# Pooling input in a buffer of its own, and VectorE's work spread over more slots of the MLP

**Profile.** How to read it: one execution, slowest core, us unless ns; L and a number is a source line. 1 busy time by engine, 2 the same in 40 slices (tenths; PEclk the granted TensorE clock), 3 DMA queues, 4 the chain that set the end, 5 groups by cost and what they waited for, 6 DMA issues and landing times.

```text
span 3685.7 us, 54328 instructions; the slowest of 8 cores (3657.5 to 3685.7 us)
## 1 busy us (share of the span) xinstructions
PE 3462.5 (94%) x17797; PEld 1614.5 (44%) x18126; DVE 2425.5 (66%) x3059; ACT 1521.2 (41%) x2958; POOL 1372.0 (37%) x798
## 2 busy tenths in 40 slices
PE   6997999999999999999999999999999999999993
PEld 2333444444444444444444444444444444444432
DVE  1643748667685948677585848587676859586652
ACT  2423425253443526263544426252534435262421
POOL 0212242534343353434333443425343433535231
PEclk9977999999999999999999999999999999999997
DMA  9999865565655464557656464655656464647647
GB/s 246 219 223 195 158 198 165 183 195 181 197 176 191 157 224 160 203 162 199 211 184 206 151 221 152 221 165 183 194 180 197 159 207 156 225 134 230 211 146 250
DMA packets 298429, 701.62 MB, mean 190 GB/s; under 512 B 205070, under 2 KB 205710, under 8 KB 234784
## 3 DMA queue, kind: packets, MB, share of 16 engines
q1 hardware_dynamic: 296236, 673.98, 57.4%
q0 software_dynamic: 1920, 24.15, 5.2%
HBM read 626.60 MB, written 65.85 MB: 188 GB/s over the span
## 4 chain that ended last, share of the span: by engine, by line
PE 76%; DVE 9%; DMA 8%; issue 4%; SPq 1%; ACT 1%; POOL 0%; DVEq 0%; POOLq 0%; ACTq 0%
PE ps L385 75%; DVE sb_nbuf L1061 2%; DVE sb_G L1057 2%; DMA sb_G<-w_ada_r 1%; DVE sb_xres L1065 1%; DMA sb_ring<-wff_b 1%; DVE sb_SM L1057 1%; DMA sb_ring<-win_b 1%; DMA sb_G<-w_out_r 1%; DMA sb_catT<-sb_nbuf 1%; DMA sb_G<-xp 1%; DVE sb_nbuf L1057 1%; DMA rows_s<-sb_rows 1%; ACT sb_G L758 1%; DMA sb_G<-sb_nbuf 1%
## 5 line engine op out<-in xcount | busy, mean ns | idle before, releaser
L385 PE MATMUL ps<-sb_ring,sb_G 128*128 128x512 bf16 (+2 forms) x5149 | 1180.3, 383 | 27.0 <-ACT sb_G L758 10.2
L385 PE MATMUL ps<-sb_h,sb_ring 128*128 128x512 bf16 (+1 forms) x4268 | 929.9, 371 | 40.1 <-DMA sb_ring<-wff_b 33.1
L385 PEld LDWEIGHTS ps<-sb_ring,sb_G 128*128 128x128 bf16 (+2 forms) x5248 | 512.6, 99 | 638.2 <-issue 52.9
L385 PEld LDWEIGHTS ps<-sb_h,sb_ring 128*128 128x128 bf16 x4352 | 409.4, 100 | 507.7 <-issue 43.0
L1485 POOL TENSOR_TENSOR sb_xres<-sb_xres,sb_TS 128x512 f32<-128x512 f32 x260 | 349.8, 1356 | 706.9 <-DVE sb_TS L1057 706.8
L385 PE MATMUL ps<-sb_G,sb_ring 128*128 128x512 bf16 (+1 forms) x2656 | 564.5, 371 | 11.8 <-ACT sb_TS L758 6.1
L758 ACT ACTIVATE sb_G<-ps,sb_vecs 128x512 bf16<-128x512 f32 (+1 forms) x544 | 360.2, 663 | 494.1 <-PE ps L385 491.8
L385 PE MATMUL ps<-sb_ring,sb_catT 128*128 128x512 bf16 (+1 forms) x2047 | 457.7, 383 | 4.0 <-DMA sb_ring<-wout_b 1.9
L1057 DVE TENSOR_TENSOR sb_G<-sb_G 128x512 bf16<-128x512 bf16 (+1 forms) x544 | 327.2, 622 | 143.7 <-ACT sb_G L758 139.4
L1485 POOL TENSOR_TENSOR sb_nbuf<-sb_nbuf,sb_eall 128x1024 bf16<-128x1024 bf16 (+1 forms) x68 | 131.9, 1940 | 761.8 <-DVE sb_nbuf L1057 761.8
L1057 DVE TENSOR_TENSOR sb_TS<-ps,sb_rows 128x512 f32<-128x512 f32 x260 | 173.8, 687 | 362.4 <-PE ps L385 358.1
(11 more groups left out here) (134 smaller groups left out, 3133.4 us busy)
## 6 DMA issues: line engine op xcount, KB each, us to landing
sb_ring<-wff_b SPq DMA_DIRECT2D x272, 1024.0 KB, 5.5
sb_ring<-win_b SPq DMA_DIRECT2D x112, 1024.0 KB, 5.5
sb_ring<-wout_b SPq DMA_DIRECT2D x64, 1024.0 KB, 5.5
sb_xres<-xp SPq DMA_DIRECT2D x64, 512.0 KB, 9.4
y_p<-sb_xres SPq DMA_DIRECT2D x64, 512.0 KB, 5.1
sb_G<-xp SPq DMA_DIRECT2D x60, 512.0 KB, 7.5
sb_G<-w_ada_r SPq DMA_DIRECT2D x16, 1024.0 KB, 22.5
wff_b<-w_ff_r POOLq DMA_DIRECT2D x16, 1024.0 KB, 17.3
```

Source lines behind the costliest of these rows:

```text
L385: return e.matmul(out, lhsT=lhsT, rhs=rhs, start=(k == 0), stop=(k == n - 1))
```

**Old kernel.**

| | before |
|---|---|
| time, median of 3 runs | 3685.75 us (3682.41 to 3694.02) |
| span of the profiled execution, slowest core (6) | 3685.7 us |
| spans of the 8 cores | 3657.5 to 3685.7 us |
| mean granted TensorE clock, by core | 0.969 to 0.976 |
| PE busy | 3462.5 us (94%) |
| DVE (VectorE) busy | 2425.5 us (66%) |
| ACT (ScalarE) busy | 1521.2 us (41%) |
| POOL (GpSimd) busy | 1372.0 us (37%) |
| chain that ended last | PE 76%, DVE 9%, DMA 8%, issue 4% |
| one tile of the steady loop | 214 us, PE busy 208.2 to 210.0 us of it |

**Computes.**

```python
def pool_mixer(u, hist, pos0, pool_w, pool_b, pool_scale):
    full = jnp.concatenate([hist, u], axis=1)               # 15 rows of history
    cs = cumsum(full)                                       # with a leading zero
    for g, w in enumerate((2, 4, 8, 16)):                   # 4 groups of 256 channels
        means.append((end[..., lo:hi] - start) / cnt)       # trailing mean over w tokens
    pooled = stack(means) - u
    out = einsum(pooled, pool_w) + pool_b
    return out * pool_scale, full[:, -15:]

def trunk_layer(x, c, ...):
    h = rms_norm(x, norm_mix_w) * (1 + sc1) + sh1
    u, z, xbc, dt_raw = split(h @ w_in)
    ya = pool_mixer(u, ...)
    yb = ssd_mixer(z, xbc, dt_raw, ...)     # conv of width 4, chunked scan, gate, grouped norm
    x = x + g1 * (concat([ya, yb]) @ w_out)
    h = rms_norm(x, norm_ffn_w) * (1 + sc2) + sh2
    f = square(relu(h @ w_ff1 + b_ff1)) @ w_ff2 + b_ff2
    return x + g2 * f
# y = rms_norm(x, final_norm_w)
```

**Patch.**

`U` gets a buffer of its own (the space comes from the scratch of the software DMA queue, set to 8192). ReLU 23 no longer waits for the pooling; instead the writers of `U` wait for the previous tile's pooling. VectorE's nine pieces of pooling groups 2 and 3 move from slots 0, 1, 2, 4, ..., 14 to slots 2, 6, 11, ..., 39; the 32 squares from slots 1 to 32 (one each) to slots 1 to 42 (three in every four); the four final scalings of tile i-1 from slots 24 to 30 to slots 36, 38, 41 and 43. In SyncE's order the stores of tile i-1 and the loads into its residual buffers come one weight load later each. At the start one load is no longer behind the first tile's pooling.

```diff
 FF2_SLOTS = (4, 10, 16, 22)
-FIN_SLOTS = (24, 26, 28, 30)
+FIN_SLOTS = (36, 38, 41, 43)
 B2_SLOTS = (32, 35, 38, 41)
-WIN_SLOTS = {0: (2, 0), 1: (2, 1), 2: (2, 2), 4: (2, 3), 6: (3, 0), 8: (3, 1), 10: (3, 2), 12: (3, 3), 14: (3, 4)}
+WIN_SLOTS = {2: (2, 0), 6: (2, 1), 11: (2, 2), 16: (2, 3), 20: (3, 0), 25: (3, 1), 30: (3, 2), 34: (3, 3), 39: (3, 4)}
+SQ_AT = [m + 1 + m // 3 for m in range(32)]
...
-    nc = bass.Bass("TRN2", target_bir_lowering=False)
+    nc = bass.Bass("TRN2", target_bir_lowering=False, dynamic_dma_scratch_size=8192)
...
-    XO, UO = 5988, 12168
+    U = sb("U", [128, 4216], BF16)
+    XO = 5988
...
-    U_p = G1[:, UO:UO + 4216].rearrange("p (k s t) -> p k s t", k=8, s=1)
-    U_s = G1[:, UO:UO + 992].rearrange("p (k s t) -> p k s t", k=8, s=4)
+    U_p = U[:, 0:4216].rearrange("p (k s t) -> p k s t", k=8, s=1)
+    U_s = U[:, 0:992].rearrange("p (k s t) -> p k s t", k=8, s=4)
...
         def u_evac(t, m):
+            if i > 0 and m == 0:
+                w.wait_ge(*po_us.at(i - 1))
+                w.wait_ge(*dv_pl.at(i - 1, 13))
...
         def relu(t, m):
-            if i + 1 < NT and m == 23:
-                w.wait_ge(*dv_pl.at(i + 1, 13))
-                w.wait_ge(*po_us.at(i + 1))
...
                 for s in range(N_SLOT):
-                    if 1 <= s <= 32:
-                        square(t, s - 1)
+                    if s in SQ_AT:
+                        square(t, SQ_AT.index(s))
...
         def halo(t):
             w.wait_ge(*dv_sc1.at(i, t.nb - 1))
+            if i > 0:
+                w.wait_ge(*dv_pl.at(i - 1, 13))
...
         chunk_in_a(0)
-        w.wait_ge(*po_us.at(0))
+        chunk_in_a(1)
         w.wait_ge(*dv_pl.at(0, 13))
         chunk_in_b(0)
-        chunk_in_a(1)
...
             y_tr(n, 1)
+            ring_load(S_F2[i] + 4)
             if i > 0 and n.p:
                 for b in range(4):
                     y_out(tiles[i - 1], b)
-            ring_load(S_F2[i] + 4)
+            ring_load(S_F2[i] + 5)
             if i > 0:
                 for b in range(n.nb):
                     w.wait_ge(*ydone(i - 1, b))
                     x_in(n, b)
-            for s in range(5, 7):
-                ring_load(S_F2[i] + s)
+            ring_load(S_F2[i] + 6)
             y_tr(n, 2)
             ring_load(S_F2[i] + 7)
```

**Estimate beforehand.** TensorE was taken to bound the steady loop. Shorter VectorE waits and the clock, 2.8 + 1.7 = 4.5 us per tile, gave 67 us over 15 tiles; less a third, the forecast was 3641 us, range 3612 to 3690.

**Effect.** The kernel now needs 1.5% more time.

The changed kernel took 3748.95 us (median of 4 runs, 3741.90 to 3752.61) against 3689.89 us of the kernel before (median of 4, 3682.41 to 3719.18): a ratio of 1.0152 with a 95% interval from 1.0127 to 1.0177. It is slower by 1.5%, about 56 us by the ratio; the two medians are 59 us apart.

The account below looks back on a forecast made before the run.

Parts of the forecast that it names:

- What bounds the stage: Steady loop: TensorE bounds it, waiting in the MLP only for VectorE's backlog, 2.1 + 0.6 us, or 2.8 us per tile.
- The tile of 214 us: Steady loop: the length taken for one tile, with TensorE busy 208 to 210 us of it.
- The emptier stretch: The 17 us behind slot 32: VectorE busy only 8.73 us, so moved work fits and both 2.8 us waits nearly vanish.
- Stretching beside GpSimd: Slots 32 to 42: squares meet GpSimd, busy 13.14 of 17 us, and lengthen; part of the third taken off.
- late weights: Stores leave about 17 us later, so the second matrix's seventh load starts near 1529, needed near 1539; shares the third off.
- The clock coming back: The 17 us with the wait: clock returns from 0.90 to 1.00, worth 1.7 us per tile.
- The strongest way to the other side: Late final scalings hold back stores and loads; TensorE waits 4 us at slot 56, 2 at slot 44; 3715 us; slower: 0.14.

**Why the prediction was wrong.**

The forecast was 3641 us, with a range of 3612 to 3690 us and 0.73 for faster; measured were 3749 us, 1.5% slower.

**The main cause.** TensorE now waits for VectorE at two new places in each tile of the steady loop, 2.45 us for the scan's y product and 3.4 us on average (4.3 us in the tile read closely) for the last square, 29.4 and 40.5 us in 12 tiles, while the old waits gave back only 23.5 us in 12. A steady tile takes 209.4 us instead of 204.9. Fifteen such tiles would lose 67 us; the first tile of the loop became 16 us shorter with the moved slots, and the measured loss is 56 us. Between the masked product at slot 31 and the last square, which the first piece at slot 44 needs, TensorE has 17.1 to 17.4 us of work of its own, and VectorE was given 24.2 us. The moved squares, the scalings and the window pieces are in this together. With all three back at their old slots the kernel took 3686.6 us, ratio 1.0006; with only the squares late 3629.0 and 3648.5 us in two runs; with only scalings and window pieces late 3653.4 us, ratio 0.9922; with squares and window pieces late but scalings early 3718.8 us, ratio 1.0095. Late scalings alone and late window pieces alone were not tried.

**What bounds the stage: right.** The forecast named VectorE's backlog at the scan's third block, 2.1 + 0.6 us per tile, as what TensorE waited for. The change cut these to 0.7 and 0.06 us. The tile of 214 us in the forecast was wrong, it is 204.9 us; this hardly moves the sum (32.7 us in 12 tiles are 2.7 us each and not 2.8).

**The emptier stretch: the step that failed.** The forecast read VectorE's 8.73 us of busy time in the 17 us behind slot 32 as room for what was moved in. A busy share says how much work there is, not how much fits ahead of a deadline. The y products wait for TensorE, GpSimd is busy 13.1 of the 17 us beside them, and all that stands ahead of slot 44 in VectorE's order has to be done by then. A sum over VectorE's order from the product to the last square would have shown it: in the changed kernel three scalings (3.37 + 1.27 + 1.28 us) and two window pieces (2 times 1.21 us) add 8.3 us to a queue that, with late squares alone, took 17.2 us and just fitted. That sum, 25.5 us, is an estimate from two traces; the measured queue is 24.2 us.

**Stretching beside GpSimd: seen, and far too small in the sum.** The forecast took off a third of the gain, about 1.5 us per tile, for it and for late weights. Final scalings went from 1.28 to 1.80 us each, squares from 0.65 to 0.73 us on average, up to 2.11 us. GpSimd's four bias additions of a tile have two in the stretch and one just ahead of it. With the four moved to the start of the MLP and nothing of VectorE's order changed, the kernel took 3676.0 us, ratio 0.9977 (0.9956 to 0.9999), and the queue fell from 24.2 to 19.9 us. So this step alone is enough to undo the loss; what the same move gives with VectorE's old slots was not tried. The Trainium skill has the rule for it, "SBUF — State Buffer", section "Who interferes with whom": a VectorE instruction with two SBUF inputs contends with a GpSimd instruction that reads SBUF, and whichever comes second is blocked until the first has finished. The traces agree: the squares and scalings have two SBUF inputs and are stretched, while the y product that reads PSUM stayed at 1.21 us in every timeline read of the changed kernel and its variants.

**The clock coming back: it fell more often instead.** The forecast counted 1.7 us per tile for a clock of 0.90 that would return to 1.00. The size is right for one drop (24 matmuls took 7.03 us in it and 5.34 us at full speed), but it was read from one tile and counted for all. In twelve stretches of one tile each (205 us, from 680 us on) the kernel before was granted 0.99 in eight and 1.00 in four, so about 1.1 us per tile was there to win. In the changed kernel (209 us, from 660 us on) none of twelve has 1.00: nine have 0.99 and three 0.98, some 15 drops, or 12 us lost on top of the 14 us of before, an estimate at 1.7 us each. In the tile read closely TensorE went at the lower level, 1.2 GHz, right behind the wait of 4.30 us, where nine matmuls took 3.77 us; behind the wait of 2.45 us sixteen took 3.62 us, the full speed. Where the waits became short the clock did come back: with only the squares late two of twelve stretches were below 1.00, with only scalings and window pieces late one. It is not the sum of the waits that decides: with squares and window pieces late but scalings early they came to 8.2 us per tile, and three of twelve were below 1.00. The Trainium skill, "TensorE: Matmul & The Clock Gate", section "HAM oscillation — how this bites in real kernels", describes matmuls that restart at the lower clock after a wait. The trace agrees for the wait of 4.30 us, with 0.90 over the 17 us around it.

**The strongest way to the other side: half right.** The forecast gave it 0.14, 3715 us, as 4 us for a weight load at slot 56 and 2 us for the last square at slot 44. The wait for the last square came and was 3.4 us. The one for weights did not: one wait of 4.8 us in 12 tiles, and none in those tiles of the kernel with late scalings and early squares, whose stores go out just as late. The wait for the y product, 2.45 us in every tile, was not in the forecast at all.

**What to carry to other kernels.**

Room in a busy second engine is to be counted between two points where the bounding engine asks it for something, in the second engine's own order, and not as a share of busy time. Here some 17.2 us were there; a queue of 17.2 us cost nothing, 20.6 us cost 3.4 us and 24.2 us cost 6.75 us per tile. The count starts at the later of the two engines: with GpSimd's additions moved, VectorE was 1.4 us ahead of TensorE at the first point, and its 19.9 us cost only 1.4 us. What the lower clock behind a wait costs, 1.7 us each time here, comes on top. Two moves that each gain can lose together, so they are to be tried one by one. Work that nobody asks for soon, like the final scaling, is what should stand beside GpSimd's long instructions.

**What was not expected of the hardware.**

More stretching of VectorE did not go with a longer time. With squares early, VectorE's final scalings took 1.93 us each and the kernel was faster than before; in the changed kernel they took 1.80 us and it was slower. VectorE's busy time in the loop was 1801.2 us of 2450 us in the former and 1791.8 us of 2500 us in the latter: the higher busy share went with the shorter time. Four GpSimd additions of 128x1024, 9.65 us together, were worth 1.8% of the whole changed kernel by where they stood (ratio 0.9977 against 1.0152).
